# Forget heads: selecting matmuls on halves of the rows, and squares of q and k in two fp32r parts

## The diff under test

It has two parts. The matmul that selects a head's cumulative gates contracts over 64 rows in place of 128, the first head's over rows 0 to 63 and the second's over rows 64 to 127; for this the gate step writes the sums' high and low parts to both halves, and `pick_r` selects in both. And the squares of q and k, which went as fp32 into one matmul with the fp32 block matrix, are rounded to fp32r on ScalarE (the copy of `square_hi`, ahead of the weight split) and their remainder is made on VectorE (`square_lo`); two fp32r matmuls then sum them. They use slot 1 of `sq_r`, as slot 0 holds `cum_r`.

```diff
--- before.py
+++ after.py
@@ -416,7 +416,7 @@
 
         def split_squares_by(n, e):
 
-            return RET_HEADS * HEAD_TILES + KT + HEAD_TILES * (n - MK_NORMS[0]) + e + 1
+            return FOX_HEADS + RET_HEADS * HEAD_TILES + KT + HEAD_TILES * (n - MK_NORMS[0]) + e + 1
 
         def landed_by(b, k):
 
@@ -617,7 +617,7 @@
 
                         if j == 0:
                             pe.wait_ge(stat_read, stat_no["mem_norm", 0])
-                        pe.wait_ge(sq_lo, RET_HEADS * HEAD_TILES + j + 1)
+                        pe.wait_ge(sq_lo, FOX_HEADS + RET_HEADS * HEAD_TILES + j + 1)
                         for a in range(2):
                             last = mm(ps[:, STAT, 0:M], avg_r[:, 2, :], sq_r[:, a, j % 2, 0:M],
                                       start=(j == 0 and a == 0), stop=(j == KT - 1 and a == 1))
@@ -627,17 +627,15 @@
                         width, t = norm_io(j)[2], norm_tiles(j)
                         pe.wait_ge(stat_read, stat_no[st])
                         if j in RET_NORMS:
-                            pe.wait_ge(sq_lo, HEAD_TILES * (j - RET_NORMS[0] + 1))
+                            pe.wait_ge(sq_lo, FOX_HEADS + HEAD_TILES * (j - RET_NORMS[0] + 1))
                         elif j in FOX_NORMS:
-                            pe.wait_ge(sq_ready, squares_by(j, 0))
+                            pe.wait_ge(sq_lo, j + 1)
                         else:
                             pe.wait_ge(sq_lo, split_squares_by(j, t - 1))
                         for e in range(t):
-                            if j in FOX_NORMS:
-                                last = mm(ps[:, STAT, :], avg[:, 0, :], sq[:, j % 2, :], start=True, stop=True)
-                                continue
                             for a in range(2):
-                                last = mm(ps[:, STAT, 0:width], avg_r[:, 1, :], sq_r[:, a, e, 0:width],
+                                last = mm(ps[:, STAT, 0:width], avg_r[:, 0 if j in FOX_NORMS else 1, :],
+                                          sq_r[:, a, 1 if j in FOX_NORMS else e, 0:width],
                                           start=(e == 0 and a == 0), stop=(e == t - 1 and a == 1))
                         last.then_inc(stat_ready, 1)
                     elif what == "fox_score":
@@ -654,8 +652,9 @@
                             mm(ps[:, SCORE + e, 0:P * (r + 1)], fox_q[rows, pair % 2, r * P:(r + 1) * P],
                                fox_k[rows, pair % 2, 0:P * (r + 1)], start=True, stop=False)
                         for e in range(2):
-                            mm(ps[:, SCORE + e, 0:P * (r + 1)], pick_r[:, head + e:head + e + 1].to_broadcast([P, P]),
-                               cum_r[:, 0:P * (r + 1)], start=False, stop=True).then_inc(sc_done, 1)
+                            rows = slice(FOX_DIM * e, FOX_DIM * (e + 1))
+                            mm(ps[:, SCORE + e, 0:P * (r + 1)], pick_r[rows, head + e:head + e + 1].to_broadcast([FOX_DIM, P]),
+                               cum_r[rows, 0:P * (r + 1)], start=False, stop=True).then_inc(sc_done, 1)
                     elif what == "fox_turn":
                         r = fox_at(j)[1]
                         if j >= 2:
@@ -832,9 +831,9 @@
                     act.wait_ge(w_used, c - SPLIT + 1)
                 run(w_split[:, 0, c % SPLIT, :], raw[:, c % RAW, :], ACT.Copy).then_inc(hi_ready, 1)
 
-            def square_hi(e, width):
-
-                run(sq_r[:, 0, e, 0:width], sq[:, e, 0:width], ACT.Copy).then_inc(sq_hi, 1)
+            def square_hi(e, width, slot):
+
+                run(sq_r[:, 0, slot, 0:width], sq[:, e, 0:width], ACT.Copy).then_inc(sq_hi, 1)
 
             def squares_of_x():
                 act.wait_ge(gains_in, 16)
@@ -912,9 +911,13 @@
                         act.wait_ge(stat_ready, sum_no["norm", n - 2 if n in FOX_NORMS else n - 1] + 1)
                     width = M if kind == "mk" else S
                     run(sq[:, n % 2 if n in FOX_NORMS else e, 0:width], src, ACT.Square).then_inc(sq_ready, 1)
-                    if n not in FOX_NORMS:
-                        act.wait_ge(sq_ready, squares_by(n, e))
-                        square_hi(e, width)
+                    act.wait_ge(sq_ready, squares_by(n, e))
+                    if n in FOX_NORMS:
+                        if n:
+                            act.wait_ge(stat_ready, sum_no["norm", n - 1] + 1)
+                        square_hi(n % 2, width, 1)
+                    else:
+                        square_hi(e, width, e)
                 elif kind == "ff":
                     act.wait_ge(w_used, c + 1)
                     act.wait_ge(h_lo, KT)
@@ -1010,7 +1013,7 @@
                             act.wait_ge(x_sum, KT + j - 1)
                         run(sq[:, j % 2, 0:M], memT[:, j, :], ACT.Square).then_inc(x_sq, 1)
                         act.wait_ge(x_sq, KT + j + 1)
-                        square_hi(j % 2, M)
+                        square_hi(j % 2, M, j % 2)
                     elif what == "mem_norm":
                         seed(st, M)
                     elif what == "mem_split":
@@ -1041,7 +1044,7 @@
                         act.wait_ge(stat_ready, sum_no["norm", n - 1] + 1)
                         run(sq[:, e, :], ps[:, PV if e == 0 else TURN, :], ACT.Square).then_inc(ret_sq, 1)
                         act.wait_ge(ret_sq, j + 1)
-                        square_hi(e, S)
+                        square_hi(e, S, e)
                     elif what == "ret_out":
                         act.wait_ge(normed, normed_by["norm", RET_NORMS[j]])
                         if j == 0:
@@ -1156,11 +1159,11 @@
 
             squares = [0]
 
-            def square_lo(e, width):
+            def square_lo(e, width, slot):
 
                 squares[0] += 1
                 dve.wait_ge(sq_hi, squares[0])
-                nc.vector.tensor_tensor(sq_r[:, 1, e, 0:width], sq[:, e, 0:width], f(sq_r[:, 0, e, 0:width]),
+                nc.vector.tensor_tensor(sq_r[:, 1, slot, 0:width], sq[:, e, 0:width], f(sq_r[:, 0, slot, 0:width]),
                                         ALU.subtract).then_inc(sq_lo, 1)
 
             def norm_input(k, src, width, tmp, dst, g, before):
@@ -1223,8 +1226,10 @@
                     g = {"fq": G_FQ, "fk": G_FK, "mq": G_MQ + e, "mk": G_MK + e}[kind]
                     scale = {"fq": -FOX_DIM ** -0.5, "mq": -(2 * P) ** -0.5}.get(kind, 1.0)
                     nc.vector.tensor_scalar(dst, src, gains[:, g:g + 1], scale, ALU.mult, ALU.mult).then_inc(tile_dve, 1)
-                    if n not in FOX_NORMS:
-                        square_lo(e, M if kind == "mk" else S)
+                    if n in FOX_NORMS:
+                        square_lo(n % 2, S, 1)
+                    else:
+                        square_lo(e, M if kind == "mk" else S, e)
                 elif kind == "ff":
 
                     z, e, lf = logits[0:FOX_HEADS, 0, :], prob[0:FOX_HEADS, 0, :], prob[0:FOX_HEADS, 1, :]
@@ -1234,9 +1239,13 @@
                     cum = fox_k[0:FOX_HEADS, 0, :]
                     link(nc.vector.tensor_tensor_scan(cum, ones_f[0:FOX_HEADS, :], lf, 0.0, ALU.mult, ALU.add))
                     nc.vector.tensor_tensor(pick_r[:], ident[:, 0:FOX_HEADS], ident[:, 32:32 + FOX_HEADS], ALU.add)
+                    link(nc.vector.tensor_tensor(stat[:], ident[:, 64:64 + FOX_HEADS], ident[:, 96:96 + FOX_HEADS], ALU.add))
+                    nc.vector.tensor_tensor(pick_r[:], f(pick_r[:]), stat[:], ALU.add)
                     link(nc.vector.tensor_scalar(cum_r, mask_w, 0.0, None, ALU.mult))
                     link(nc.vector.tensor_copy(cum_r[0:FOX_HEADS, :], cum))
-                    nc.vector.tensor_tensor(cum_r[32:32 + FOX_HEADS, :], cum, f(cum_r[0:FOX_HEADS, :]),
+                    nc.vector.tensor_copy(cum_r[64:64 + FOX_HEADS, :], cum)
+                    nc.vector.tensor_tensor(cum_r[32:32 + FOX_HEADS, :], cum, f(cum_r[0:FOX_HEADS, :]), ALU.subtract)
+                    nc.vector.tensor_tensor(cum_r[96:96 + FOX_HEADS, :], cum, f(cum_r[0:FOX_HEADS, :]),
                                             ALU.subtract).then_inc(cum_ready, 1)
                 elif kind in ("o_fox", "o_ret", "o_mem"):
                     b = ("o_fox", "o_ret", "o_mem").index(kind)
@@ -1305,7 +1314,7 @@
                         link(nc.vector.tensor_tensor(rot2[:], a, sin, ALU.mult))
                         nc.vector.tensor_tensor(dst[:, 1, :], dst[:, 1, :], rot2[:], ALU.add).then_inc(rotated_dve, 1)
                     elif what == "mem_sq":
-                        square_lo(j % 2, M)
+                        square_lo(j % 2, M, j % 2)
                     elif what == "mem_split":
                         dve.wait_ge(normed, normed_by["mem_norm", 0])
                         dve.wait_ge(o_lo, 2 * KT)
@@ -1351,7 +1360,7 @@
                         dve.wait_ge(tile_act, count_before(READ_BY_ACT, FIRST["rk"] + 6 * h + 5 + e))
```

(2 more changed lines are left out.)

## The program it belongs to

```python
log_f = jax.nn.log_sigmoid((ff + b_forget[l]).astype(jnp.float32))
fo = forgetting_attention(rms_norm(heads(fq, FOX_HEADS), fox_q_norm[l]),
                          rms_norm(heads(fk, FOX_HEADS), fox_k_norm[l]),
                          heads(fv, FOX_HEADS), log_f)
# in it, for a block of 128 queries (c is the cumulative sum of log_f):
cum = jnp.cumsum(log_f, axis=1).transpose(0, 2, 1)
logits = (jnp.einsum('bhqd,bhkd->bhqk', qi, kh).astype(jnp.float32) * scale
          + ci[..., None] - cum[:, :, None, :])
logits = jnp.where(key_pos[None, :] <= q_pos[:, None], logits, -jnp.inf)
p = jax.nn.softmax(logits, axis=-1).astype(v.dtype)
return jnp.einsum('bhqk,bhkd->bhqd', p, vh)
```

## The kernel as it stood

| what | value |
|---|---|
| median of 3 runs | 1270.15 us (1270.05 to 1272.37) |
| profiled execution: time, span | 1268.51 us, 1266.7 us |
| mean granted TensorE clock | 0.98 of full speed |
| busy: TensorE, VectorE, ScalarE, GpSimd | 94%, 60%, 52%, 26% |
| forget-head stage | about 62 to 271 us of the span |
| a steady round, 179 to 202 us (23.0 us) | TensorE 22.68 busy, VectorE 13.93, ScalarE 14.83, GpSimd 12.36, granted clock 1.00 |
| VectorE, 128x512: gain multiplication, subtraction of squares | 0.74, 0.69 us |
| VectorE in the gate step: `pick_r` sum, cast 16x512, subtraction 16x512 | 0.17, 0.41, 0.68 us |

### Its profile

One profiled execution on the slowest core, in us unless ns is written; L12 is line 12 of the kernel. 1 busy time (PEld: TensorE's weight loads), 2 busy tenths in 40 slices (PEclk: granted clock), 3 DMA queues, 4 the chain that ended last, 5 costly groups with the idle time before them and its releaser, 6 DMA issues.

```text
span 1266.7 us, 16507 instructions
## 1 busy us (share of the span) xinstructions
PE 1196.6 (94%) x5511; PEld 946.5 (75%) x5511; DVE 757.0 (60%) x1088; ACT 663.6 (52%) x999; POOL 330.2 (26%) x281
## 2 busy tenths in 40 slices
PE   7989999999999999999999999999948999999994
PEld 5766666668787778778888777777837888888883
DVE  4746656532323465543555554354377999999994
ACT  5446666662221344344536455622255887888882
POOL 3046555400002163442104354000002221223221
PEclk9999999999999999999999999999967999999997
DMA  6221101103223222223223521125276999999991
GB/s 235 98 67 50 51 34 51 50 34 111 90 99 108 84 92 75 76 83 117 88 95 134 166 84 50 50 84 174 86 270 226 378 396 394 401 395 386 393 376 38
DMA packets 59529, 198.51 MB, mean 157 GB/s; under 512 B 10646, under 2 KB 11414, under 8 KB 59344
## 3 DMA queue, kind: packets, MB, share of 16 engines
q1 hardware_dynamic: 51504, 183.13, 39.7%
q0 software_dynamic: 7680, 14.41, 3.2%
q10 hardware_dynamic: 288, 0.21, 0.0%
HBM read 198.52 MB, written 12.58 MB: 167 GB/s over the span
## 4 chain that ended last, share of the span: by engine, by line
PE 78%; DMA 6%; DVE 4%; issue 4%; ACT 4%; POOL 3%; DVEq 0%; POOLq 0%; ACTq 0%; SPq 0%
PE ps L565 39%; PE ps L772 13%; PE ps L558 11%; DMA work<-out_x,out_i 3%; DMA out_x<-work,out_i 2%; ACT work L825 2%; PE ps L654 2%; PE ps L674 1%; PE ps L685 1%; PE ps L698 1%; PE ps L573 1%; PE ps L722 1%; DVE h_split L1509 1%; PE ps L657 1%; PE ps L637 1%
## 5 line engine op out<-in xcount | busy, mean ns | idle before, releaser
L565 PE MATMUL ps<-h_split,w_split 128*128 128x512 f32 x1752 | 444.9, 405 | 3.0 <-issue 1.6
L565 PEld LDWEIGHTS ps<-h_split,w_split 128*128 128x128 f32 x1752 | 325.4, 189 | 92.6 <-issue 27.2
L1154 DVE TENSOR_TENSOR w_split<-big,w_split 128x1024 fp32r<-128x1024 f32 x137 | 190.1, 1389 | 173.2 <-ACT w_split L825 172.0
L772 PE MATMUL ps<-h_split,o_split 128*128 128x512 f32 x1152 | 276.6, 398 | 6.4 <-DVE h_split L1509 3.4
L825 ACT ACTIVATE h_split<-big 128x1024 fp32r<-128x1024 f32 (+1 forms) x200 | 208.3, 1044 | 97.0 <-PE ps L772 52.5
L772 PEld LDWEIGHTS ps<-h_split,o_split 128*128 128x128 f32 x1152 | 217.0, 191 | 53.6 <-DVE h_split L1509 5.9
L1509 DVE TENSOR_TENSOR h_split<-big,h_split 128x1024 fp32r<-128x1024 f32 x192 | 224.6, 1219 | 7.4 <-ACT h_split L825 5.3
L825 ACT ACTIVATE w_split<-big 128x1024 fp32r<-128x1024 f32 x137 | 144.2, 1054 | 116.2 <-PE ps L565 57.2
L565 PE MATMUL ps<-o_split,w_split 128*128 128x512 f32 (+1 forms) x768 | 156.7, 363 | 1.1 <-DVE work L1225 0.9
L565 PEld LDWEIGHTS ps<-o_split,w_split 128*128 128x128 f32 x768 | 130.9, 188 | 23.8 <-issue 1.9
L825 ACT ACTIVATE work<-ps 128x512 f32<-128x512 f32 (+1 forms) x96 | 51.4, 541 | 120.5 <-PE ps L565 42.1
(11 more groups left out here) (206 smaller groups left out, 1196.1 us busy)
## 6 DMA issues: line engine op xcount, KB each, us to landing
big<-in_experts SPq DMA_DIRECT2D x192, 512.0 KB, 6.1
big<-in_w SPq DMA_DIRECT2D x137, 512.0 KB, 3.3
big<-in_xT SPq DMA_DIRECT2D x4, 512.0 KB, 7.1
big<-in_x SPq DMA_DIRECT2D x1, 2048.0 KB, 7.5
out_x<-big SPq DMA_DIRECT2D x4, 512.0 KB, 4.0
h<-big SPq DMA_DIRECT2D x4, 512.0 KB, 7.1
work<-in_decay POOLq DMA_DIRECT2D x4, 256.0 KB, 3.0
big<-in_memT SPq DMA_DIRECT2D x1, 1024.0 KB, 5.6
```

What stands on the lines that cost most here:

```text
L565: last = mm(out, w[:, k * P:(k + 1) * P], x[:, a, k, :], start=(k == 0 and n == 0), stop=(k == KT - 1 and n == 2))
L772: last = mm(ps[:, first_bank + half, :], x[:, a, kk, :], w[:, half * 512:(half + 1) * 512], start=(kk == 0 and n == 0), stop=(kk == depth ...
L1154: nc.vector.tensor_tensor(w_split[:, 1, c % SPLIT, :], raw[:, c % RAW, :], f(w_split[:, 0, c % SPLIT, :]), ALU.subtract).then_inc(lo_ready, 1)
```

## A guess before measuring

The prediction took TensorE as busy almost throughout the forget-head stage, with ScalarE's loop hardly less tied and limiting the gain. Start +2.7, seven rounds -2.1, last round -0.3 gave +0.3 us: 1270.4 us, range 1266.6 to 1273.2.

## Measured

Run time stayed within half a per cent, up by 0.34%.

The changed kernel takes 1275.23 us as a median of 13 runs (1273.14 to 1278.31), the kernel before 1270.63 us (1268.78 to 1272.37, 13 runs). The ratio is 1.0034, with a 95% interval of 1.0026 to 1.0043: slower by about 4.6 us, where 1270.4 us, no change, was forecast.

A forecast was written before the change was run, and what follows sets the result against it.

The forecast's parts named there:

- TensorE would be relieved by 1.8 us a round: Forget-head rounds: norm sums of 0.46 us for 0.86, twice a round, and overlapping selecting matmuls alone win TensorE 1.8 us.
- 1.0 had been estimated: Selecting matmuls on separate halves of the rows: overlap saves 0.1 to 0.35 us a score step, 1.0 a round.
- ScalarE's loop would take the gain back: Forget-head rounds: ScalarE is hardly less tied than TensorE; copies of 0.63 us, twice a round, lengthen its loop about 1.35.
- the sum: ScalarE's loop in a round: 22.86 less 1.67 us of waits for TensorE is 21.2, plus about 1.35 makes 22.55.
- this loop would be 22.55 us, so that a round loses 0.3: ScalarE's loop: 22.55 us against rounds of 22.86, so 2.1 us won over seven rounds and 0.3 in the last.
- the first scores would come 2.7 us later: Stage's start: new VectorE work delays the first norm's sum from 72.3 to about 75.5 us; scores come 2.7 later.
- 0.4 us shorter: First norm's sum at the stage's start: as two fp32r passes it takes 0.46 us instead of 0.86.
- the first round would not differ from the others: Forget-head stage: 0.3 us lost in each of seven rounds and 0.3 in the last, with no separate first-round term.
- The other side: ScalarE's loop absorbs the copies in its waits, rounds get 1.2 us shorter, 1264.0 us; faster by over 0.2%: chance 0.25.
- the named cases: Whole kernel: chances 0.25 faster by over 0.2%, 0.53 within 0.2%, 0.22 slower; the one case spelled out was 1264.0 us.

The follow-up runs named there:

- the start alone undone: The changed kernel, but the squares of the first pair's q and k go through one fp32 matmul as before, with no copy or subtraction: 1273.18 us, ratio 1.0022.

## Looking back

### Why the prediction was wrong

The kernel became 4.6 us slower, 1275.23 against 1270.63 us; the forecast was no change, 1270.4, and the upper end of its range was 1273.2.

**The main cause.** It is the split of the squares into two fp32r parts. With the selecting matmuls alone changed the kernel took 1265.8 us, 4.5 less than the 1270.25 of the kernel before in the same series; with the squares alone changed it took 1276.3. The split of the squares costs in two places. At the stage's start it puts VectorE's queue in front of the first norm's sum, and the first scores come at 95.5 us instead of 91.5; with the first pair's squares left as they were they came at 91.55 us, and the time fell by 2.0 us, to 1273.2. Half of these 4.0 us need the other part too, whose longer gate step stands ahead in VectorE's queue: with the squares alone changed the first scores came at 93.5 us. And in every round of a pair of heads it adds 1.18 us (22.03 to 23.21), which is more than the 0.83 that the selecting matmuls save. In the rounds the extra time is VectorE's: it meets GpSimd's operations at other places than before, and ScalarE waits longer for it (3.25 us for the 512-key row minimum, where it waited 2.11).

**That TensorE would be relieved by 1.8 us a round: right in kind, a little large.** Over a whole round its busy time fell from 22.55 to 21.00 us, so by 1.55. The selecting matmuls on separate halves of the rows gave 0.83 of it, where 1.0 had been estimated: with them alone the round fell from 22.86 to 22.03 us.

**That ScalarE's loop would take the gain back: right in kind.** With the longer selecting matmuls put back beside the new squares, TensorE has 0.76 us more to do and the round stays, 23.23 against 23.21. ScalarE's waits of 1.14 and 0.53 us for TensorE, which the sum took as its slack, are gone. It is the chain of ScalarE's copy and weight split, VectorE's weight split and row minimum, and ScalarE's exponential that sets the round.

**That this loop would be 22.55 us, so that a round loses 0.3: the step that failed.** It was 23.21, and the round grew by 0.35. The sum lengthened the loop by the copies and kept ScalarE's waits for VectorE at their old length, which means every VectorE operation at the duration of the trace before, with the weight split 1.44 us in the middle of a round. The wait for the 512-key row minimum went from 2.11 to 3.25 us instead: the split takes 2.30 us there, and 1.23 where GpSimd rests. ScalarE's later copy and VectorE's new subtraction move this split between GpSimd's last two multiplications for the norm. These took 1.27 and 2.16 us before and take 1.83 and 2.17 now: the subtraction holds up the first, and the split waits for it. Without four of GpSimd's five operations the split took 1.23 us, the wait 1.90 and the round 21.87 us; with the same operations taken from the kernel that has fp32 squares and the new selecting matmuls, the round stayed, 22.02 against 22.03, and the wait went from 2.32 to 1.90. So without GpSimd's operations the squares in two parts make a round no longer, and with them ScalarE's wait is 0.93 us longer than with fp32 squares (3.25 for 2.32). The split's extra 0.86 us is more than the 0.66 by which the sum fell short; which other term of it was 0.2 too large was not tried. The Trainium skill, "SBUF — State Buffer", section "SBUF: two separate sides", says that VectorE and GpSimd share a pair of ports as an exclusive lock, which a VectorE instruction with two SBUF inputs contends for with a GpSimd instruction that reads SBUF, and which is held for the whole instruction. By that rule such a pair takes turns; the trace agrees, with the split ending 1.23 us after GpSimd's first multiplication had ended, to 0.15 us, and GpSimd's second ending 1.27 us after the split, to 0.1. The trace of before already held splits of two lengths in a round, 1.44 us beside GpSimd and 1.23 without it, and one of 2.35 us at the stage's start, and the prediction read over the difference.

**That the first scores would come 2.7 us later: right in kind, a third too small.** The first sum started at 75.59 us, as forecast (75.5). But it was not 0.4 us shorter: behind a wait of 3.04 us TensorE ran at the 1.2 GHz level (a granted clock of 0.52 from 75.6 to 79.0 us). And the two chains of GpSimd operations behind it took 7.33 and 7.29 us to what they release, where they had taken 7.01 and 6.95: their multiplications met VectorE's new subtractions and shifted splits (one took 2.15 us for 1.29). With 3.33 for the sum's later start and 0.04 for its own duration and signals, that makes 3.33 + 0.04 + 0.32 + 0.34 = 4.0 us.

**That the first round would not differ from the others.** From the first scores to the first value product it took 25.0 us, 24.1 before. With the selecting matmuls alone it took 23.75 us, and with the start alone undone 25.04, so the squares in two parts make this too. Both weight splits of this round take 2.31 us, where they took 1.21 and 1.65 before; what each adds to the 0.95 us was not tried.

**The other side.** The strongest case was put on the faster side, with 1264.0 us if ScalarE's waits absorbed the copies and the rounds got 1.2 us shorter. With GpSimd's work in place they got 0.35 us longer; without four of its five operations they were 21.87 us, 1.0 shorter than before. A slower side of this size was not among the named cases, though the same rows held it.

What stays open: the trace has the end of the kernel 7.4 us later and the medians 4.6, and undoing the start moved the first scores by 4.0 us and the median by 2.0. The traces are single executions, the runs of one kernel spread over 2 to 5 us, and the two series in which the kernel before was run have medians 0.4 us apart, so how much of each cost reaches the end is known only roughly. The rounds of the two kernels without GpSimd's operations come from one execution each.

### What to carry to other kernels

When a change moves work off a full engine onto two with idle time, don't count their busy shares: follow the loop that passes through them once per round, and add the new operations to it. If their queues run in a fixed order, an operation put ahead of another shifts it in time, and its old duration holds only if what runs beside it stays the same; look at the slowest instances of that operation in the trace (2.35 and 1.44 beside 1.23 us here) and ask what they met. And test the two halves of a change apart: here one half gave 4.5 us, and the other cost 6.0 alone and 9.4 on top of the first.

### What the runs showed of the hardware

- Two fp32r matmuls that contract over 64 rows each, on separate halves, overlap: at 512 keys both start at 203.40 us, 0.03 us behind the start of the second q and k product, where the two over 128 rows started at 198.62 and 198.96, the first 0.53 us behind that start. By the starts in the timelines, the product of q and k with the selecting matmuls took 1.29 us at 512 keys (202.84 to 204.13) against 1.63 (197.56 to 199.19), and 0.75 against 0.97 at 256 (194.11 to 194.86 and 188.06 to 189.03).
- VectorE's and GpSimd's operations on SBUF delay each other, and the rows fit waits for a whole operation: a split of 1.23 us became 2.30 (and 2.35 in the kernel before), and a multiplication of 1.27 us became 2.17 (2.16 before). VectorE's scaling of 128x384 exponentials took 1.26 us beside GpSimd and 0.42 without it.
- A wait of TensorE of 3.04 us was followed by a granted clock of 0.52 from 75.6 to 79.0 us; in the run with the first pair's squares as before, without this wait, the clock over the same time was 1.00. In the run with the selecting matmuls alone a wait of 2.04 us was followed by 0.62 from 246 to 250 us, while the steady rounds with a wait of 1.62 us had 1.00.
